# A two-layer hybrid diffusion step on one core: constants loaded in two parts, the latent unit as float32r products, the sixth modulation group read before the gates

## The chip, the cores and the metric

The kernel runs on one core of one Trainium2 chip. The metric is the device time of one execution in microseconds (us), lower being better. TensorE (PE) multiplies matrices into eight PSUM banks, VectorE (DVE), ScalarE (ACT) and GpSimd (POOL) work element by element, and SyncE (SP) issues most of the DMA transfers. Each engine executes its own instructions in the order in which they were written and waits for the others through semaphores.

## What is computed

Two groups of 128 tokens (a context pass and a denoising step) go through two layers of width 1024. The two groups stand side by side as 256 columns. In a layer:

```python
sh1, sc1, g1, sh2, sc2, g2 = adaln_params(c, p['ada_w'], p['ada_b'])   # silu(c) @ ada_w + ada_b, 6 x 1024
h = modulate(x, p['norm1_w'], sh1, sc1)                                # rms_norm(x) * (1 + sc1) + sh1
q, k, v, g, gf, gb, u_conv, cq, ckv, krope = split_projection(h, p['w_in'])   # 1984 columns
mix = concat(gla_mixer(q, k, v, g, gf, gb), conformer_conv(u_conv), mla(cq, ckv, krope))
x = x + g1 * (mix @ p['w_out'])
x = x + g2 * hier_moe(modulate(x, p['norm2_w'], sh2, sc2), p)          # 32 experts, top 1 group, top 2 of it
```

The first layer computes its own six modulation vectors and, at its end, the first two (shift and scale) of the second layer.

## The kernel before

**The head.** SP loads xT (the tokens, features on partitions), then all constants (`cst`, L557), then eight 1 MiB blocks of modulation weights into `ada0` (L559). ACT and PE square and sum the features. PE multiplies each `ada0` block as it lands (`four_units`, L979) and turns the two results (L987). DVE makes shift and amplitude from them (L1556 to L1564). SP waits for the sixth `ada0` block and then issues the input weights into `ring`, a buffer of six slots: the latent unit `U_CKV` (128 x 1536: 128 latent columns, 32 of the rotary key and 32 of the gate inputs, for each of 8 slices of 128 features), then the units Q, K, CQ, A, B, V and G of 256 columns each. A slot is released when the work on it is done.

**The first norm.** Four pairs of feature slices are handled one after the other (`first_norm` on ACT and on DVE). For each pair ACT scales three of the four quarters of hT (L709) and DVE the fourth (L1495). ACT rounds the pair to float32r as `x_hi` (L720), DVE writes the rest as `x_lo` (L1513). The weights of each unit but the latent one are split in the same way: ACT copies the slot to `win_hi` (L701 for Q, L759 for the others), DVE writes `win_lo` (L1500 for Q, L1578 for the others). The two buffers of each kind are taken in turn, even units in buffer 0 and odd ones in buffer 1.

**The latent unit** (L1047 and L1048) multiplies the float32 weights in the ring with the float32 hT: for each of 8 slices one product of 128 output rows and one of 64, each of 256 columns. A pair of slices needs only hT of that pair. **The other units** (L1027) take three float32r products a slice: high by high, high by low and low by high, each 128x128 by 128x256. Each float32 product shows as two matmul instructions in the trace.

**The end of the mixing part.** After the output projection (L1264) PE computes the router's logits, modulation group 4 and the turned tokens, in the first layer also modulation group 5 (the sixth) into bank 7 (L979), then the positions of the chosen tokens (L1316 to L1320). PE turns the sixth group's rows (L987), and DVE reads them into `rawA` (L1592, in `modulation(5, B[7])`). DVE meanwhile ranks the experts, writes `tok_lo` (L1796) and the selection matrix `Sr` (L1811, `slot_sets`), and computes the gates (L1873 to L1880). Then PE gathers the tokens of the first eight experts in four pieces into banks 4 to 7 (L1331).

**The experts.** 47 tiles of 32 slots follow, 32 main ones with weights of three 1 MiB blocks each and 15 for spilled tokens, in four sets of buffers. Sets 0 and 1 lie in `ring`, sets 2 and 3 in `later`. SP issues a block when the tile that used the buffer four tiles before is done. In the first layer the experts in `ring` must wait for the modulation weights of groups 4 and 5 to be used up.

## Time and profile before

| what | value |
| --- | --- |
| runs | 911.99, 908.01, 911.51 us; median 911.51 us |
| the profiled execution | 909.8 us, of which 908.0 us is the span of its instructions |
| PE busy | 833.4 us (92%) |
| DVE busy | 418.1 us (46%) |
| ACT busy | 328.0 us (36%) |
| mean granted TensorE clock | 0.965 of full speed |
| DMA | 291 MB moved, 321 GB/s in the mean |

The profile comes from one execution. Times in it are us from the start of its span. A row of the timeline begins with the start and the length, and ends in square brackets with the idle time of the engine before it and what ended that. The granted clock is 1.00 at 2.4 GHz and 0.50 at 1.2 GHz.

### The profile page before, as it was taken

How to read it: one execution, taken by the hardware profiler on the slowest of the kernel's cores; microseconds unless marked ns; L12 is line 12 of the kernel's file. 1: busy time of each engine (PE TensorE's matmuls, PEld its weight loads, DVE VectorE, ACT ScalarE, POOL GpSimd, SP SyncE). 2: the span in 40 equal slices, each digit the busy share in tenths (PEclk: the TensorE clock that was granted, in tenths of full speed). 3: DMA queues.
4: the chain of work that ended last, by engine and by line, in shares of the span. 5: the costliest groups of instructions: out<-in, count | busy, mean ns of one | idle time of the engine just before them, and what ended most of it. 6: DMA issues, size and time to landing. Idle time of an engine off the chain costs nothing.

```text
span 908.0 us, 20611 instructions
## 1 busy us (share of the span) xinstructions
PE 833.4 (92%) x8888; PEld 579.3 (64%) x8888; DVE 418.1 (46%) x893; ACT 328.0 (36%) x722; POOL 137.9 (15%) x140
## 2 busy tenths in 40 slices
PE   5699989997959999999988998999799999999996
PEld 3299756875626666665554985678756566666554
DVE  1349988254303332222254798861753232323225
ACT  2457227142313232232345851451433233323332
POOL 0000100000302231224200002000012222222410
PEclk9799999998979999999998998999699999999998
DMA  9954945949999999999962457364599999999971
GB/s 374 420 225 137 392 186 217 380 178 395 424 417 414 414 414 414 415 412 414 385 258 105 175 210 294 147 257 160 243 361 369 410 415 410 415 415 410 411 283 47
DMA packets 66858, 291.02 MB, mean 321 GB/s; under 512 B 22084, under 2 KB 22564, under 8 KB 40656
## 3 DMA queue, kind: packets, MB, share of 16 engines
q1 hardware_dynamic: 47216, 279.28, 76.0%
q0 software_dynamic: 17728, 9.84, 3.6%
q8 instruction: 71, 1.16, 0.5%
q10 hardware_dynamic: 1824, 0.58, 0.3%
q14 instruction: 19, 0.16, 0.0%
HBM read 376.22 MB, written 1.47 MB: 416 GB/s over the span
## 4 chain that ended last, share of the span: by engine, by line
PE 78%; DMA 11%; DVE 6%; ACT 3%; SPq 1%; issue 1%; ACTq 0%; DVEq 0%
PE bank L1361 16%; PE bank L1027 9%; PE bank L1392 8%; PE bank L1404 7%; PE bank L1264 6%; DMA ring<-in_moe_w 5%; PE bank L1331 5%; PE bank L1372 5%; PE bank L979 4%; DMA later<-in_moe_w 3%; DMA ada<-in_ada 3%; PE bank L1145 2%; PE bank L1047 1%; PE bank L1434 1%; PE bank L1048 1%; PE bank L1168 1%
## 5 line engine op out<-in xcount | busy, mean ns | idle before, releaser
L1909 DVE TENSOR_TENSOR hid<-bank,act 128x64 f32<-128x64 f32 x94 | 21.1, 225 | 251.5 <-ACT act L937 251.5
L929 ACT ACTIVATE part<-bank 128x256 f32<-128x256 f32 x94 | 36.1, 384 | 187.0 <-PE bank L1361 186.8
L1404 PE MATMUL bank<-sT,hT 128*128 128x256 f32 (+1 forms) x384 | 101.8, 392 | 0.0
L1361 PE MATMUL bank<-later,hg 128*32 128x256 f32 x1536 | 94.1, 386 | 7.8 <-DMA later<-in_moe_w 6.2
L1361 PE MATMUL bank<-ring,hg 128*32 128x256 f32 x1472 | 90.5, 387 | 11.6 <-DMA ring<-in_moe_w 8.5
L1901 DVE COPY hT<-bank 32x256 f32<-32x256 f32 x188 | 78.0, 415 | 5.8 <-PE bank L1392 2.5
L1361 PEld LDWEIGHTS bank<-ring,hg 128*32 128x32 f32 x1472 | 44.3, 111 | 47.1 <-issue 12.2
L1361 PEld LDWEIGHTS bank<-later,hg 128*32 128x32 f32 x1536 | 45.8, 111 | 44.2 <-issue 11.2
L922 ACT ACTIVATE hT<-bank 32x256 f32<-32x256 f32 x188 | 70.9, 377 | 6.6 <-PE bank L1392 3.1
L1372 PEld LDWEIGHTS bank<-cst,part 128*128 128x128 f32 x376 | 49.0, 190 | 37.9 <-ACT part L929 26.3
L674 POOL DMA_INDIRECT ring<-in_moe_w,row_up x28 | 28.3, 1010 | 289.6 <-DVE row_down L1846 218.1
L1404 PEld LDWEIGHTS bank<-sT,hT 128*128 128x128 f32 (+1 forms) x384 | 66.4, 191 | 6.3 <-issue 0.8
L937 ACT ACTIVATE act<-bank 128x64 f32<-128x64 f32 x94 | 21.1, 224 | 132.9 <-PE bank L1372 132.9
L1331 PE MATMUL bank<-Sr,tok_hi 128*128 128x256 f32 x192 | 59.0, 337 | 4.7 <-DVE rawA L1592 2.9
L1372 PE MATMUL bank<-cst,part 128*128 128x64 f32 x376 | 61.7, 286 | 0.0
L1264 PE MATMUL bank<-mixT,ring 128*128 128x256 f32 x256 | 55.6, 379 | 0.0
L1027 PE MATMUL bank<-x_hi,win_hi 128*128 128x256 f32 x192 | 55.5, 289 | 0.0
L1027 PE MATMUL bank<-x_lo,win_hi 128*128 128x256 f32 x192 | 54.3, 283 | 0.0
L1027 PE MATMUL bank<-x_hi,win_lo 128*128 128x256 f32 x192 | 54.3, 283 | 0.0
L1392 PE MATMUL bank<-later,hid 128*32 128x256 f32 x768 | 50.5, 380 | 3.7 <-DVE hT L1901 3.0
L1682 DVE SCALAR_TENSOR_TENSOR acc<-zp,vecs,acc 128x256 f32<-128x256 f32 x120 | 52.8, 482 | 1.9
L1264 PEld LDWEIGHTS bank<-mixT,ring 128*128 128x128 f32 x256 | 48.5, 190 | 6.5
(316 smaller groups left out, 1433.8 us busy)
## 6 DMA issues: line engine op xcount, KB each, us to landing
later<-in_moe_w SPq DMA_DIRECT2D x96, 1024.0 KB, 11.0
ring<-in_moe_w SPq DMA_DIRECT2D x96, 1024.0 KB, 11.3
ring<-in_ada SPq DMA_DIRECT2D x40, 1024.0 KB, 7.7
ring<-in_win SPq DMA_DIRECT2D x14, 1024.0 KB, 8.6
ada<-in_ada SPq DMA_DIRECT2D x8, 1024.0 KB, 15.3
ring<-in_wout SPq DMA_DIRECT2D x8, 1024.0 KB, 6.8
ops<-in_ops POOLq DMA_DIRECT2D x2, 1616.5 KB, 13.9
ring<-in_win_ckv SPq DMA_DIRECT2D x2, 768.0 KB, 8.5
```

The lines of the kernel that those rows point to most:

```text
L922: ins = act.activation(yS[CAP * j:CAP * j + CAP, q % 2, c * 256:c * 256 + 256], B[5][CAP * c:CAP * c + CAP, 0:256], ACT.Copy)
L929: act.activation(part[:, par, :], B[4][:, 0:256], ACT.Copy).then_inc(part_ready.sem, 1)
L979: ins = pe.matmul(bank[CM * t:CM * t + CM, 0:256], condS[:, k, :], w[:, k % 2, t * 256:t * 256 + 256], start=(k == 0), stop=(k == KT - 1))
L1027: ins = pe.matmul(out, weights, moving, start=(k == 0 and j == 0), stop=(k == KT - 1 and j == 2))
L1264: ins = pe.matmul(B[WOUT_BANKS[u]][:, f * T:f * T + T], w[:, k, f * P:f * P + P], mixT[:, k, :], start=(k == 4 and f == 0), stop=(k == 1), ...
L1331: ins = pe.matmul(bank[:, (k % 2) * 256:(k % 2) * 256 + 256], tok[:, s, k, :], Sr[:, chunk % 2, s, :], start=(n == 0), stop=(n == 3))
L1361: ins = pe.matmul(B[4][CAP * c:CAP * c + CAP, 0:256], hg[:, buf, k + c % 2, c0:c0 + CAP], w[c // 2][:, (k + c % 2) * 256:(k + c % 2) * 256 ...
L1372: ins = pe.matmul(B[6][:, m * 2 * CAP:(m + 1) * 2 * CAP], part[:, i % 2, m * P:m * P + P], cst[:, C_SEL:C_SEL + 2 * CAP], start=True, stop ...
L1392: ins = pe.matmul(B[5][CAP * c:CAP * c + CAP, 0:256], hid[:, i % 2, m * CAP:m * CAP + CAP], w[:, m * D + c * 256:m * D + c * 256 + 256], s ...
L1404: ins = pe.matmul(B[r][:, j * T:j * T + T], yS[rows, q % 2, (2 * r + j) * P:(2 * r + j + 1) * P], sT[rows, q % 2, :], start=(q == 0 and j ...
L1682: ins = dve.scalar_tensor_tensor(acc[:, m, :, :], src, w, acc[:, m, :, :], ALU.mult, ALU.add)
L1901: ins = dve.tensor_copy(yS[CAP * j:CAP * j + CAP, q % 2, c * 256:c * 256 + 256], B[5][CAP * c:CAP * c + CAP, 0:256])
```

## The change

1. The constants are loaded in two parts. The identity and the ones (256 of 1692 columns) stay ahead of the modulation weights. The other 1436 columns follow behind the input weights of Q. PE, DVE and POOL wait for the second part before they first use it.
2. The latent unit is split into high and low parts, held in buffer 0 of `win_hi` and `win_lo`, and is computed as 48 float32r products instead of 16 float32 ones. It waits for x_hi and x_lo of each pair. The second product of a slice takes the last 128 of the 192 columns and not the last 64. Since unit K uses buffer 0 too, K's high copy now waits for the latent unit to be done (`u > 1`).
3. DVE reads the sixth modulation group right after the first selection matrix. PE waits for it before the fourth piece of the gathering and not before the first.

```diff
-            sp.dma_start(cst[:, :], a["consts"]).then_inc(cst_landed, 16)
+            sp.dma_start(cst[:, 0:C_BLK], a["consts"][:, 0:C_BLK]).then_inc(cst_landed, 16)
...
                 for u in range(WIN_UNITS - 1):
                     input_unit(u)
+                    if l == 0 and u == U_Q:
+                        sp.dma_start(cst[:, C_BLK:C_END], a["consts"][:, C_BLK:C_END]).then_inc(cst_landed, 16)
...
+            def latent_high(l):
+
+                g = win_at(U_CKV)
+                ring_wait(act, l, slot_at(g), g // RING + 1)
+                act.activation(win_hi[0][:, 0:KT * CKV_COLS], ring[:, slot_at(g), 0:KT * CKV_COLS], ACT.Copy).then_inc(ckv_hi_ready.sem, 1)
...
+            latent_high(0)
...
-                    if u > 2:
+                    if u > 1:
                         act.wait_ge(*unit_done.at(l, win_at(u - 2) + 1))
...
                 if l + 1 < L:
+                    latent_high(l + 1)
                     first_high(l + 1)
...
-                w = slot_of(U_CKV)[:, 0:KT * CKV_COLS].rearrange("p (k n) -> p k n", n=CKV_COLS)
+                w_hi, w_lo = (part[0][:, 0:KT * CKV_COLS].rearrange("p (k n) -> p k n", n=CKV_COLS) for part in (win_hi, win_lo))
+
+                def latent_products(k, w, x, last=False):
+                    pe.matmul(B[1][:, 0:T], w[:, k, 0:P], x[:, k, :], start=(k == 0 and w is w_hi and x is x_hi), stop=last, skip_group_check=True)
+                    return pe.matmul(B[1][:, T:2 * T], w[:, k, CKV_COLS - P:CKV_COLS], x[:, k, :], start=False, stop=last, skip_group_check=True)
+
+                pe.wait_ge(*ckv_hi_ready.at(l, 1))
                 for k in range(KT):
                     if k % 2 == 0:
-                        pe.wait_ge(*h_ready.at(l, k // 2 + 1))
-                        pe.wait_ge(*hd_ready.at(l, k // 2 + 1))
-                    pe.matmul(B[1][:, 0:T], w[:, k, 0:P], hT[:, k, :], start=(k == 0), stop=(k == KT - 1), skip_group_check=True)
-                    ins = pe.matmul(B[1][NOPE:P, T:2 * T], w[:, k, P:CKV_COLS], hT[:, k, :], start=False, stop=(k == KT - 1), skip_group_check=True)
+                        pe.wait_ge(*xhi_ready.at(l, k // 2 + 1))
+                        pe.wait_ge(*xlo_ready.at(l, k // 2 + 1))
+                    latent_products(k, w_hi, x_hi)
+                    latent_products(k, w_hi, x_lo)
+                pe.wait_ge(*ckv_lo_ready.at(l, 1))
+                for k in range(KT):
+                    ins = latent_products(k, w_lo, x_hi, k == KT - 1)
                 ins.then_inc(unit_done.sem, 1)
-                pe.wait_ge(*xlo_ready.at(l, 4))
                 input_unit(U_Q, B[6])
...
+                pe.wait_ge(cst_landed, 32)
                 pe.wait_ge(*la_ready.at(l, 1))
...
                 if next_units(l):
-                    pe.wait_ge(*mod_ready.at(l, 6))
+                    pe.wait_ge(*mod_ready.at(l, 5))
                 pe.wait_ge(*toklo_ready.at(l, 4))
                 pe.wait_ge(*sr_ready.at(l, 1))
                 for piece in range(PIECES):
+                    if piece == 3 and next_units(l):
+                        pe.wait_ge(*mod_ready.at(l, 6))
                     gathered(0, piece, B[4 + piece])
...
+            def latent_low(l):
+
+                dve.wait_ge(*ckv_hi_ready.at(l, 1))
+                dve.tensor_tensor(win_lo[0][:, 0:KT * CKV_COLS], ring[:, slot_at(win_at(U_CKV)), 0:KT * CKV_COLS],
+                                  win_hi[0][:, 0:KT * CKV_COLS].bitcast(F32), ALU.subtract).then_inc(ckv_lo_ready.sem, 1)
...
-                    if l == 0 and j == 3:
-                        first_low(l)
+                    if l == 0 and j == 1:
+                        latent_low(l)
+                first_low(l)
...
                 first_norm(l)
                 input_lo(U_K)
+                dve.wait_ge(cst_landed, 32)
...
                 slot_sets(0)
+                if next_units(l):
+                    modulation(5, B[7])
...
                 dve.wait_ge(*gate_ready.at(l, 1))
-                if next_units(l):
-                    modulation(5, B[7])
...
                 if l + 1 < L:
-                    first_low(l + 1)
+                    latent_low(l + 1)
                 inverse_root(l, 2)
```

**DVE in the first norm of the first layer.** The rows before, from the first scaling of hT to the low part of unit K's weights:

```order
L1495 TENSOR_SCALAR hT<-hT,amp,modA 128x128 [waits hs_ready]
L1513 TENSOR_TENSOR x_lo<-hT,x_hi 128x512 [waits xhi_ready]
L1495 TENSOR_SCALAR hT<-hT,amp,modA 128x128 [waits hs_ready]
L1513 TENSOR_TENSOR x_lo<-hT,x_hi 128x512 [waits xhi_ready]
L1495 TENSOR_SCALAR hT<-hT,amp,modA 128x128 [waits hs_ready]
L1513 TENSOR_TENSOR x_lo<-hT,x_hi 128x512 [waits xhi_ready]
L1500 TENSOR_TENSOR win_lo<-ring,win_hi 128x2048 [waits winhi_ready]
L1513 TENSOR_TENSOR x_lo<-hT,x_hi 128x512 [waits xhi_ready]
L1578 TENSOR_TENSOR win_lo<-ring,win_hi 128x2048 [waits winhi_ready]
```

The same stretch in the changed kernel:

```order
L1519 TENSOR_SCALAR hT<-hT,amp,modA 128x128 [waits hs_ready]
L1543 TENSOR_TENSOR x_lo<-hT,x_hi 128x512 [waits xhi_ready]
L1524 TENSOR_TENSOR win_lo<-ring,win_hi 128x1536 [waits ckv_hi_ready]
L1519 TENSOR_SCALAR hT<-hT,amp,modA 128x128 [waits hs_ready]
L1543 TENSOR_TENSOR x_lo<-hT,x_hi 128x512 [waits xhi_ready]
L1519 TENSOR_SCALAR hT<-hT,amp,modA 128x128 [waits hs_ready]
L1543 TENSOR_TENSOR x_lo<-hT,x_hi 128x512 [waits xhi_ready] x2
L1524 TENSOR_TENSOR win_lo<-ring,win_hi 128x2048 [waits winhi_ready]
L1609 TENSOR_TENSOR win_lo<-ring,win_hi 128x2048 [waits winhi_ready]
```

The latent unit's low part is new behind the first x_lo, and unit Q's low part moved from ahead of the last x_lo to behind it. In the second layer it moved there too, from ahead of the whole norm, and the latent low part took its place.

**ACT behind the first norm of the first layer.** Before, from the last x_hi to the copy of unit Q's result:

```order
L720 ACTIVATE x_hi<-hT 128x512 [waits hd_ready,h_ready]
L759 ACTIVATE win_hi<-ring 128x2048 [waits ring_landed5]
L770 ACTIVATE raw_c<-bank 128x256 [waits unit_done]
L771 ACTIVATE kr<-bank 32x2x128
L773 ACTIVATE gfb<-bank 32x256
L775 ACTIVATE qT<-bank 128x2x2x128 [waits unit_done]
```

The same stretch in the changed kernel:

```order
L731 ACTIVATE x_hi<-hT 128x512 [waits hd_ready,h_ready]
L771 ACTIVATE win_hi<-ring 128x2048 [waits unit_done,ring_landed5]
L782 ACTIVATE raw_c<-bank 128x256 [waits unit_done]
L783 ACTIVATE kr<-bank 32x2x128
L785 ACTIVATE gfb<-bank 32x256
L787 ACTIVATE qT<-bank 128x2x2x128 [waits unit_done]
```

Nothing moved here, but unit K's high copy gained a wait for the latent unit, and the three copies of the latent unit's results stand behind it.

**DVE at the end of the first layer's routing.** Before, from the positions to the first copy of gathered tokens:

```order
L1811 TENSOR_TENSOR Sr<-pos,cst 128x512 [waits dve_chain]
L1871 TENSOR_REDUCE nspill<-spills 32x1
L1873 TENSOR_REDUCE rv<-rv 128x2 [waits rexp_ready]
L1874 TENSOR_TENSOR rv<-rv 128x16 [waits dve_chain]
L1875 TENSOR_REDUCE rv<-rv 128x2 [waits dve_chain]
L1876 TENSOR_TENSOR rv<-rv 128x2 [waits dve_chain]
L1877 RECIPROCAL rv<-rv 128x2 [waits dve_chain]
L1878 TENSOR_TENSOR rv<-rv 128x16 [waits dve_chain]
L1880 TENSOR_TENSOR gate<-rv 128x32 [waits dve_chain]
L1880 TENSOR_TENSOR gate<-rv 128x32
L1592 COPY rawA<-bank 128x16 [waits adaT_psum,gate_ready]
L1889 COPY hg<-bank 128x512 [waits hg_psum,out_stored]
```

The same stretch in the changed kernel:

```order
L1843 TENSOR_TENSOR Sr<-pos,cst 128x512 [waits dve_chain]
L1624 COPY rawA<-bank 128x16 [waits adaT_psum]
L1905 TENSOR_REDUCE nspill<-spills 32x1
L1907 TENSOR_REDUCE rv<-rv 128x2 [waits rexp_ready]
L1908 TENSOR_TENSOR rv<-rv 128x16 [waits dve_chain]
L1909 TENSOR_REDUCE rv<-rv 128x2 [waits dve_chain]
L1910 TENSOR_TENSOR rv<-rv 128x2 [waits dve_chain]
L1911 RECIPROCAL rv<-rv 128x2 [waits dve_chain]
L1912 TENSOR_TENSOR rv<-rv 128x16 [waits dve_chain]
L1914 TENSOR_TENSOR gate<-rv 128x32 [waits dve_chain]
L1914 TENSOR_TENSOR gate<-rv 128x32
L1921 COPY hg<-bank 128x512 [waits hg_psum,out_stored,gate_ready]
```

The copy of the sixth group (rawA) moved from behind the gates to right behind the selection matrix.

## Rows read from the trace of the kernel before

**Rows 1.** Page, the chain that ended last, share of the span by engine.

```profile
PE 78%; DMA 11%; DVE 6%; ACT 3%; SPq 1%; issue 1%; ACTq 0%; DVEq 0%
```

**Rows 2.** Chain in order of time, whole span (start us, us, what).

```profile
5.98 23.49 DMA ada<-in_ada
29.51 1.93 PE bank L979 x16
...
46.33 5.95 PE bank L1027 x48
```

**Rows 3.** DMA, 0 to 80 us: GB/s in 40 slices; an issue, KB, us to landing.

```profile
GB/s 16 237 421 432 422 434 422 430 426 438 414 438 410 422 429 431 424 429 440 413 371 419 385 90 389 422 410 279 12 41 356 127 33 291 209 70 311 147 0 0
...
cst<-in_consts SPq DMA_DIRECT2D x1, 846.0 KB, 6.9
```

**Rows 4.** Timeline, 0 to 75 us, first layer's norm and latent unit.

```profile
31.51 0.38 ACT L747 ACTIVATE xn<-bank 128x256 f32<-128x256 f32 x1 [11.61 <-PE bank L979]
...
33.77 1.26 ACT L709 ACTIVATE hT<-hT,modA,amp 128x128 f32<-128x128 f32 x3 [1.88 <-DVE hT L1495]
...
35.13 1.19 PE L1047 MATMUL bank<-hT,ring 128*128 128x256 f32 x2 [2.50 <-ACT hT L709]
...
35.73 0.69 DVE L1513 TENSOR_TENSOR x_lo<-hT,x_hi 128x512 fp32r<-128x512 f32 x1 [1.73 <-ACT x_hi L720]
...
40.23 0.70 PE L1047 MATMUL bank<-hT,ring 128*128 128x256 f32 x2
...
41.44 0.70 PE L1047 MATMUL bank<-hT,ring 128*128 128x256 f32 x2
...
41.77 2.28 DVE L1500 TENSOR_TENSOR win_lo<-ring,win_hi 128x2048 fp32r<-128x2048 f32 x1
...
42.31 0.63 ACT L720 ACTIVATE x_hi<-hT 128x512 fp32r<-128x512 f32 x1
...
42.85 1.90 ACT L759 ACTIVATE win_hi<-ring 128x2048 fp32r<-128x2048 f32 x1
```

**Rows 5.** Windows: length, PE, PEld, DVE, ACT, POOL busy, PEclk, DMA share, GB/s.

```profile
38.00:39.00 1.00, 1.00 (x4) 0.19 (x2) 0.49 (x2) 1.00 (x1) 0.00 (x0) 0.79 1.04 439
...
485.00:486.00 1.00, 1.00 (x4) 0.19 (x2) 0.00 (x0) 0.97 (x4) 0.00 (x0) 0.72 0.06 16
```

**Rows 6.** Timeline, 460 to 505 us, second layer's norm and latent unit.

```profile
480.05 1.19 PE L1047 MATMUL bank<-hT,ring 128*128 128x256 f32 x2 [5.37 <-ACT hT L709]
...
480.65 0.69 DVE L1513 TENSOR_TENSOR x_lo<-hT,x_hi 128x512 fp32r<-128x512 f32 x1 [1.13 <-ACT x_hi L720]
...
486.09 0.69 DVE L1513 TENSOR_TENSOR x_lo<-hT,x_hi 128x512 fp32r<-128x512 f32 x1 [1.12 <-ACT x_hi L720]
...
492.17 0.39 PE L1027 MATMUL bank<-x_hi,win_hi 128*128 128x256 f32 x1
```

**Rows 7.** Timeline, 183 to 222 us, PE and DVE at the end of routing.

```profile
203.98 0.44 PE L987 MATMUL bank<-cst,std 128*128 128x128 f32 x2
207.33 0.58 PE L1331 MATMUL bank<-Sr,tok_hi 128*128 128x256 f32 x1 [2.91 <-DVE rawA L1592]
...
207.93 0.42 PE L1331 MATMUL bank<-Sr,tok_hi 128*128 128x256 f32 x1
208.14 0.41 PE L1331 MATMUL bank<-Sr,tok_lo 128*128 128x256 f32 x1
...
204.89 0.69 DVE L1811 TENSOR_TENSOR Sr<-pos,cst 128x512 fp32r<-128x512 f32 x1
...
207.10 0.17 DVE L1592 COPY rawA<-bank 128x16 f32<-128x16 f32 x1
```

**Rows 8.** Waits of PE, 216 to 470 us (us in total, times, longest).

```profile
PE bank L1361 <- DMA ring<-in_moe_w: 8.5, 5, 4.5
PE bank L1361 <- DMA later<-in_moe_w: 6.2, 1, 6.2
```

**Rows 9.** Windows of 2 us, first expert tiles of the first layer (columns as rows 5).

```profile
218.00:220.00 2.00, 1.69 (x32) 0.78 (x24) 0.32 (x2) 1.86 (x4) 0.00 (x0) 1.00 0.89 322
```

More of the change, by code:

```diff
@@ L423, in build @@
         xlo_ready = signal("xlo_ready", 4)
+        ckv_hi_ready = signal("ckv_hi_ready")
+        ckv_lo_ready = signal("ckv_lo_ready")
         winhi_ready = signal("winhi_ready", WIN_UNITS - 1)
@@ L656, in _ @@
                 pool.wait_ge(*kd_ready.at(l, 1))
+                pool.wait_ge(cst_landed, 32)
                 pool.wait_ge(*qs_ready.at(l, 4))
```

## The prediction

> **What bounds the kernel.** I read the page's chain by engine first: TensorE holds 78% of it and DMA 11% [rows 1]. So time goes where PE's own order grows shorter or an idle gap of PE closes, and only where no transfer stands behind it. The chain in order of time gives three stretches. Up to 29.5 us it is the modulation weights, and PE multiplies the last block when it has landed [rows 2]. Through the layers it is PE. In the first layer's experts it changes between PE and the expert weights: PE waits 8.5 + 6.2 = 14.7 us for DMA there, six times [rows 8]. The same view of the second layer's experts (656 to 900 us) has no DMA in it, so what reaches the start of those experts early ends early. Then I read each changed stretch in the timeline, the granted clock in the windows, and the GB/s line of the head.
>
> **Constants in two parts.** 1436 of 1692 columns leave the queue ahead of the modulation weights: 1436 x 128 x 4 bytes = 0.735 MB. The slices of the head carry 414 to 440 GB/s [rows 3], so at 425 GB/s the last block lands 1.73 us earlier. PE's first work needs only the identity and the ones, which land earlier too. The second part goes behind Q's weights and ahead of K's. Those bytes were ahead of K before as well, so K, CQ, A and B land when they did, and K isn't copied before 42.85 us [rows 4]. The constants' own transfer took 6.9 us from issue to landing [rows 3]; even at three times that the second part, issued right behind Q's weights and before 25 us, is there at 46 us, and its first readers come behind Q's unit, later than 52 us. The cost of the second part is therefore nothing, and the term is **-1.73 us**. Its ends are 0 (if something other than bytes paced the blocks) and -1.8.
>
> **The latent unit, first layer.** In this paragraph I keep the clock of the trace before and take the 1.73 off only in the sum. Before, PE could start with hT of the first pair at 35.13 and took a slice in 41.44 - 40.23 = 1.21 us once its clock was up; it was bound by itself and reached Q at 46.33 [rows 2, 4]. Now 48 products cost 5.95/48 = 0.124 us each at the full clock [rows 2] and 208.14 - 207.93 = 0.21 us at half [rows 7]. That is 5.95 us instead of about 9.7, but they can't run before their data. ACT's order for x_hi stays: the last x_hi ends at 42.31 + 0.63 = 42.94 [rows 4]. Unit Q's low part (2.28 us) no longer stands ahead of the last x_lo, so that one is done at 42.94 + 0.04 + 0.69 = 43.67. Behind it remain the last pair's 8 high products and all 16 with the low weights, 24 in all. At the full clock that ends at 43.67 + 24 x 0.124 = 46.65, at half at 43.67 + 24 x 0.213 = 48.78. Each earlier pair gives PE 8 products, 1.7 us at half, and the pairs come at 36.42, about 39.1, 41.85 and 43.67, so PE idles between them until about 41.85. The clock was at half when the unit started at 35.13 and rose inside 38 to 39 us (mean 0.79, so at 38.4), 3.3 us after PE began to be busy without a gap; in the second layer it rose at 485.45 (mean 0.72), 5.4 us after 480.05 [rows 4, 5, 6]. I take the middle, 4.4 us after 41.85: 12 products at half, 12 at full, so the unit ends at 47.7, against 46.33. That is **+1.4 us**, with +0.3 (full clock) and +2.7 (half to the end and a little into Q) as ends. Unit Q's low part ends at 43.67 + 2.28 = 45.95 and is not what Q waits for.
>
> What the split adds elsewhere is covered. The latent high copy has 1536 columns, between 0.63 us at 512 and 1.90 at 2048, so 1.5 us [rows 4]; it sits in ACT's idle stretch from 31.89 to 33.77. The low part on DVE (between 0.69 and 2.28, so 1.75 us) sits behind the first x_lo, in 36.42 to 38.2, and the second x_lo ends at about 39.1 instead of 38.2. The new wait of K's high copy moves that copy from 42.85 to about 47.7; behind it on ACT are three copies (about 1.2 us), so PE has the gate inputs at 50.8 and needs them at Q's end, 53.7. DVE's low part of K ends at about 51.9, needed at 55.6. This cover of 2.9 us and more falls only if the latent unit ran late by itself.
>
> A rule speaks against this edit. The Trainium skill, "TensorE: Matmul & The Clock Gate", section "Loop structure matters more than you think", says that a loop which makes PE wait between matmuls lets it run cold, and that dense work keeps it warm. The rows on the rise of the clock agree; by that rule alone the first layer's term would be its upper end, +2.7.
>
> **The latent unit, second layer.** No weights are waited for here, and ACT's order again sets x_hi. The last x_lo ends at 486.09 + 0.69 = 486.78 [rows 6] and stays there. x_lo of the four pairs comes at 481.34, 483.15, 484.97 and 486.78, 1.81 us apart, and 8 products at half take 1.70: PE is busy nearly without a gap from 481.34. With a rise 3.3 to 5.4 us later (484.6 to 486.8) the last 24 run at the full clock: 486.78 + 2.98 = 489.76, against 492.17. That is -2.4; if the small gaps count and the rise comes at 488.3, -1.8; at half throughout 491.9, -0.3. I take **-2.3 us**. Q's low part now stands behind the last x_lo and ends at 486.78 + 2.28 = 489.06, 0.7 us before it is needed: this is what is late next, and it would cap the gain at 3.1. It is passed on whole, since the second layer's experts wait for no DMA.
>
> **The sixth group.** PE is ready at 203.98 + 0.44 = 204.4 and waited until 207.33 for rawA at 207.10. Its selection matrix is there at 204.89 + 0.69 = 205.58 [rows 7]. The gathering can start at 205.65, 1.68 us earlier; the copy of rawA (0.17 us) is done long before the fourth piece. But DMA is what this stretch of the first layer waits for: the expert weights in `ring` were released by the sixth group's products, which the edit doesn't move, and from there the queues are full until PE's waits of 14.7 us have been paid [rows 8]. PE would only wait 1.7 us longer. The one hole I find is a share of 0.89 in 218 to 220 us [rows 9], 0.11 x 2 = 0.2 us that an earlier issue of the fifth expert's weights can fill. Ends 0 and -4.1 (rival B below); I take the row, **-0.2 us**.
>
> **Sum.** -1.73 + 1.4 - 2.3 - 0.2 = -2.8 us. The profiled execution took 909.8 us (span 908.0 and 1.8 around it), so 907.0. It lay 1.7 us below the median of 911.51 shown, and the three runs spread over 4 us. On the scale of the median the forecast is 911.5 - 2.8 = **908.7 us**. That is 0.3%, and about 0.5% (4.6 us) is what a measurement of this kernel can tell from no change.
>
> **Rivals.**
> A. The clock is up early in both latent units. If bursts of 8 products are enough to raise it, the first layer costs +0.3 and the second gains 2.4: -1.73 + 0.3 - 2.4 - 0.2 = -4.0, so 907.5. For it: PE is busy 60% of the time from 36.4 us. Against it: before, each rise came behind gapless work.
> B. The sixth group's gain arrives. If the first layer's experts follow PE's start and not the transfers, 1.68 us arrive, and if the clock doesn't fall in the shortened gap (1.2 us instead of 2.9), up to 26 products save 0.09 us each, 2.4 more: -2.6 - 4.1 = -6.7, or -4.3 without the clock. So 904.8 to 907.2. Against it: the waits for DMA.
> C. Slower. The place is the latent unit of the first layer. If PE's bursts leave the clock at half in both latent units, the first costs +2.7 and the second gains only 0.3, and if the modulation weights are paced by something other than bytes the head gives nothing: +2.4, so 913.9; with the head's gain +0.7, 912.2. It decides where the two units together cost more than the 1.9 us that head and sixth group give. For it: in the first layer PE idles between the pairs. Against it: in the second the gaps are a tenth of a us.
> D. The split does nothing for time, since x_lo is late anyway: PE has no work left to hide. Then only the head is left: -1.7, 909.8. It needs both units to end where they did.
>
> **Chances.** Forecast 0.5, A 0.15, B 0.13, C 0.14, D 0.08. Faster by over 0.5% needs 4.6 us: most of B, half of A with the spread of runs, and a small part of the forecast, 0.24. Slower by over 0.5% is only C's far end with an unlucky median, 0.05. The rest, 0.71, is within 0.5%. The range goes from B's 904.8 to C's 912.2.
>
> **What would show it.** Last modulation block in the head at 27.8 us instead of 29.5. Latent unit of the first layer: clock at half past 40 us, Q's first product at 47.7 - 1.7 = 46.0 us, so at about the same time as before. Second layer: 3 us and no more between the last x_lo and Q. The gathering starts right behind the first selection matrix, and PE's DMA waits in the first layer's experts grow from 14.7 to about 16.2 us. The forecast is wrong if the end of the first layer's experts moves by more than 1.5 us against Q's start of that layer, if the clock in the first latent unit rises before 40 us, or if unit K's copy makes PE wait behind Q.

## The result and the profile after

| | before | after |
|---|---|---|
| median of 7 runs, us | 910.17 (908.01 to 912.45) | 904.75 (903.43 to 906.66) |
| profiled execution, us (its span) | 909.8 (908.0) | 904.49 (902.7) |

The ratio is 0.9938, with a 95% interval of 0.9921 to 0.9954. The change makes the kernel 0.62% faster, 5.6 us, where 2.8 us were forecast; the spans of the two profiled executions differ by 5.3 us. The forecast time, 908.7 us, stood on the median of 911.51 us of three runs; over seven runs the kernel before has 910.17. So of the 4.0 us between 908.7 and 904.75, 1.3 come from that scale and not from the change. In the new kernel the same statements have other line numbers: modulation products L992, latent unit L1058 and L1059, float32r units L1040, gathering L1353, first expert products L1385.

The page after, its first line and the chain that ended last, answers to [rows 1]:

```profile
span 902.7 us, 20683 instructions
PE 77%; DMA 11%; DVE 7%; ACT 3%; SPq 1%; issue 1%; ACTq 0%; DVEq 0%
```

The chain in order of time (start, duration, what) answers to [rows 2]:

```profile
6.05 21.62 DMA ada<-in_ada
27.71 1.93 PE bank L992 x16
45.69 5.76 PE bank L1040 x48
```

The last block of modulation weights is multiplied at 27.71 instead of 29.51. Unit Q starts at about the same time as before (its first record is at 45.52): 1.8 us have come in the head and 1.1 of them have gone again in the latent unit.

Timeline after, latent unit of the first layer (start, duration, engine, line, operation, tiles; in brackets the idle time before and what ended it), answers to [rows 4]:

```profile
31.97 1.26 ACT L720 ACTIVATE hT<-hT,modA,amp 128x128 f32<-128x128 f32 x3 [0.51 <-DVE hT L1519]
...
34.77 0.55 PE L1058 MATMUL bank<-x_hi,win_hi 128*128 128x256 f32 x1 [3.93 <-DVE x_lo L1543]
...
37.29 0.55 PE L1058 MATMUL bank<-x_hi,win_hi 128*128 128x256 f32 x1 [0.48 <-DVE x_lo L1543]
...
40.20 0.55 PE L1058 MATMUL bank<-x_hi,win_hi 128*128 128x256 f32 x1 [0.86 <-DVE x_lo L1543]
...
41.18 0.69 DVE L1543 TENSOR_TENSOR x_lo<-hT,x_hi 128x512 fp32r<-128x512 f32 x1 [1.12 <-ACT x_hi L731]
...
41.79 2.28 DVE L1530 TENSOR_TENSOR win_lo<-ring,win_hi 128x2048 fp32r<-128x2048 f32 x1
...
43.01 0.39 PE L1058 MATMUL bank<-x_hi,win_hi 128*128 128x256 f32 x1
...
43.23 0.30 PE L1059 MATMUL bank<-x_hi,win_hi 128*128 128x256 f32 x1
...
45.52 0.28 PE L1040 MATMUL bank<-x_hi,win_hi 128*128 128x256 f32 x1
...
45.78 1.92 ACT L771 ACTIVATE win_hi<-ring 128x2048 fp32r<-128x2048 f32 x1 [4.64 <-PE bank L1059]
```

PE works in bursts of 8 products and waits for x_lo ahead of the second and the third; the fourth burst follows the third without a gap. A product takes 0.41 us until 43.0 and 0.28 from 43.4 on. The windows of that time (length; busy PE, PEld, DVE, ACT, POOL; granted clock, DMA share, GB/s) put the rise at 43.26, because 0.87 is the mean of a quarter at a half and three quarters at one:

```profile
42.00:43.00 1.00, 1.00 (x6) 1.00 (x5) 1.00 (x1) 0.00 (x0) 0.00 (x0) 0.50 1.00 418
43.00:44.00 1.00, 1.00 (x10) 1.00 (x9) 1.00 (x1) 0.00 (x0) 0.00 (x0) 0.87 1.03 426
```

Timeline after, second layer, answers to [rows 6]:

```profile
478.81 0.55 PE L1058 MATMUL bank<-x_hi,win_hi 128*128 128x256 f32 x1 [6.80 <-DVE x_lo L1543]
...
483.43 0.69 DVE L1543 TENSOR_TENSOR x_lo<-hT,x_hi 128x512 fp32r<-128x512 f32 x1 [1.12 <-ACT x_hi L731]
...
484.04 2.29 DVE L1530 TENSOR_TENSOR win_lo<-ring,win_hi 128x2048 fp32r<-128x2048 f32 x1
...
487.21 0.28 PE L1040 MATMUL bank<-x_hi,win_hi 128*128 128x256 f32 x1
```

From the end of the last x_lo (484.12) to Q it is 3.1 us; before it was 492.17 - 486.78 = 5.4.

Timeline after, end of routing, PE and then DVE, answers to [rows 7]:

```profile
203.03 0.44 PE L1000 MATMUL bank<-cst,std 128*128 128x128 f32 x2
...
204.78 0.36 PE L1353 MATMUL bank<-Sr,tok_hi 128*128 128x256 f32 x1 [1.31 <-DVE rawA L1624]
...
204.97 0.28 PE L1353 MATMUL bank<-Sr,tok_lo 128*128 128x256 f32 x1
205.09 0.28 PE L1353 MATMUL bank<-Sr,tok_hi 128*128 128x256 f32 x1
...
209.58 1.93 PE L1385 MATMUL bank<-later,hg 128*32 128x256 f32 x32 [0.78 <-ACT hg L925]
```

```profile
203.94 0.69 DVE L1843 TENSOR_TENSOR Sr<-pos,cst 128x512 fp32r<-128x512 f32 x1
...
204.55 0.17 DVE L1624 COPY rawA<-bank 128x16 f32<-128x16 f32 x1
```

The gathering starts 0.15 us behind the selection matrix (PE had idled 1.3 us, not 2.9), and its products stand 0.12 us apart from the first on: the clock has not fallen. PE's waits after, 211 to 468 us (total, times, longest), answer to [rows 8]:

```profile
PE bank L1385 <- DMA ring<-in_moe_w: 7.9, 5, 3.3
PE bank L1385 <- DMA later<-in_moe_w: 5.3, 2, 4.8
```

They became 13.2 us, not 16.2. To compare stages, I took eight points that both traces have and subtracted one from the next (us). "First scaling" is ACT's first hT of the layer, "first tok_lo" is DVE's first row that writes `tok_lo`, and "first residual" is DVE's first row that adds the experts' result to xT:

| stretch | before | after | change |
|---|---|---|---|
| start to first scaling of hT, first layer | 33.77 | 31.97 | -1.80 |
| from there to Q's first product | 12.49 | 13.55 | +1.06 |
| Q to the first tok_lo (end of routing) | 155.65 | 155.43 | -0.22 |
| first tok_lo to the first residual after the experts | 266.70 | 264.99 | -1.71 |
| from there to first scaling of hT, second layer | 10.08 | 10.08 | 0 |
| from there to Q's first product | 13.48 | 11.19 | -2.29 |
| Q to the first gathering product | 158.13 | 157.86 | -0.27 |
| from there to the residual after the experts | 243.38 | 243.30 | -0.08 |

The changes add up to -5.3 us. The three terms on head and latent units came as forecast, within 0.4 us each. The sixth group gave 1.7 us where 0.2 were forecast.

### The profile page after: what moved, and what is told of

It reads as the page before. It is cut to its first block, busy times and chain, and to the rows that moved or that the text cites. A ratio compares the mean times of both kernels' runs of the same rounds, so it can differ in the third digit from the quotient of the medians.

```text
span 902.7 us, 20683 instructions
## 1 busy us (share of the span) xinstructions
PE 828.3 (92%) x8920; PEld 586.2 (65%) x8920; DVE 421.5 (47%) x895; ACT 330.7 (37%) x724; POOL 138.2 (15%) x140
## 4 chain that ended last, share of the span: by engine, by line
PE 77%; DMA 11%; DVE 7%; ACT 3%; SPq 1%; issue 1%; ACTq 0%; DVEq 0%
PE bank L1385 16%; PE bank L1040 9%; PE bank L1416 8%; PE bank L1428 7%; PE bank L1286 6%; DMA ring<-in_moe_w 5%; PE bank L1353 5%; PE bank L1396 5%; PE bank L992 4%; DMA later<-in_moe_w 4%; DMA ada<-in_ada 2%; PE bank L1167 2%; PE bank L1458 1%; PE bank L1190 1%; PE bank L1461 1%; DVE xT L1571 1%
## 5 line engine op out<-in xcount | busy, mean ns | idle before, releaser
L1385 PE MATMUL bank<-later,hg 128*32 128x256 f32 x1536 | 94.4, 387 | 6.9 <-DMA later<-in_moe_w 5.3
L1385 PE MATMUL bank<-ring,hg 128*32 128x256 f32 x1472 | 89.9, 385 | 11.0 <-DMA ring<-in_moe_w 7.9
L1385 PEld LDWEIGHTS bank<-later,hg 128*32 128x32 f32 x1536 | 45.8, 111 | 43.5 <-issue 10.9
L1385 PEld LDWEIGHTS bank<-ring,hg 128*32 128x32 f32 x1472 | 44.1, 110 | 46.0 <-issue 11.6
L1353 PE MATMUL bank<-Sr,tok_hi 128*128 128x256 f32 x192 | 57.6, 331 | 3.1 <-DVE Sr L1843 1.7
L1040 PE MATMUL bank<-x_hi,win_hi 128*128 128x256 f32 x192 | 55.3, 288 | 0.0
L1040 PE MATMUL bank<-x_lo,win_hi 128*128 128x256 f32 x192 | 54.3, 283 | 0.0
L1040 PE MATMUL bank<-x_hi,win_lo 128*128 128x256 f32 x192 | 54.3, 283 | 0.0
```

The costliest lines, as they stand in the source:

```text
L1040: ins = pe.matmul(out, weights, moving, start=(k == 0 and j == 0), stop=(k == KT - 1 and j == 2))
L1353: ins = pe.matmul(bank[:, (k % 2) * 256:(k % 2) * 256 + 256], tok[:, s, k, :], Sr[:, chunk % 2, s, :], start=(n == 0), stop=(n == 3))
L1385: ins = pe.matmul(B[4][CAP * c:CAP * c + CAP, 0:256], hg[:, buf, k + c % 2, c0:c0 + CAP], w[c // 2][:, (k + c % 2) * 256:(k + c % 2) * 256 ...
```

## The experiments

Ratios are to the kernel before, measured on the same chip, with 95% intervals.

**One part at a time.** Three kernels take one part each of the diff shown above: `e1_constants` the two loads and the waits for the second, `e2_latent` the latent unit, `e3_sixth` the modulation's last group (mod_ready and its place on DVE).

> Only the constants in two parts, the rest as before. Theory H (each part acts by itself; the part of the gain that was not forecast comes from the sixth group through holes in the expert transfers): the last modulation block lands 1.75 us earlier, Q's first product comes at 44.5 us instead of 46.3, and the whole gains 1.8 us. Theory X (the unforecast gain comes from the constants, for example through better placed transfers in the first layer): 3 us or more.

> Only the latent unit in float32r products. H: first layer, Q's first product at 47.3 us instead of 46.3 (1.0 later), second layer 2.2 earlier counted from that layer's norm, together with 0.4 of small gains in the mixing parts -1.6 us. My forecast of these two terms was +1.4 and -2.3, so -0.9. Under theory X' (the latent unit carries the unforecast gain) -3 us or more.

> Only the sixth group read before the gates. My forecast: -0.2 us. H: the gathering starts 1.7 us earlier and runs at the full clock, the first expert tile starts 3.9 us earlier, and of these 1.4 to 1.7 us arrive at the end of the first layer's experts, because the GB/s of 218 to 226 us no longer fall to 320. Theory P (the experts of the first layer follow PE and not the transfers): -3.9 us arrive.

| | ratio | interval | span, us | what moved against the trace of before, us |
|---|---|---|---|---|
| e1_constants | 0.9977 | 0.9963 to 0.9991 | 907.3 | head -1.8; Q to tok_lo +1.0 |
| e2_latent | 0.9970 | 0.9952 to 0.9988 | 908.1 | latent +2.4 in layer 1, -2.3 in layer 2 |
| e3_sixth | 0.9975 | 0.9958 to 0.9992 | 905.0 | tok_lo to residual -1.7 |

Each part alone makes the kernel faster, by 2.1 to 2.7 us. The product of the three ratios is 0.9922, at the lower end of the interval of the whole change (0.9921 to 0.9954). In the traces each part alone moves its own stretch as it does in the kernel after: the head by -1.8, the second layer's latent unit by -2.3, the stretch behind tok_lo by -1.7. So nothing speaks against the parts simply adding, though the ratios alone couldn't show it to better than a few us. The intervals of `e1_constants` and `e2_latent` reach up to 3.4 and 4.4 us, so what speaks against theories X and X' is the traces and not the ratios. The third alone, which was to be worth almost nothing, is worth as much as each of the others.

The second one also shows why its expectation is hard to read in one execution. In this execution the clock rose at 48.3, which is 14.4 us after the first scaling of hT; with the whole change it was 43.3, or 11.3 us after it, though PE had the same bursts to work on:

```profile
47.00:48.00 1.00, 1.00 (x7) 1.00 (x6) 0.00 (x0) 0.00 (x0) 0.00 (x0) 0.50 0.04 16
48.00:49.00 1.00, 1.00 (x9) 1.00 (x9) 0.00 (x0) 0.00 (x0) 0.00 (x0) 0.85 0.00 0
```

That is the +2.4, near the far end of the prediction's term, while the median over its runs gained 2.7 us. The first layer's term is thus no one number. Eight traces have one of the two codes: from the first scaling to Q the old one (before, `e1_constants`, `e3_sixth`, `e5_warm`) took 12.49, 12.52, 12.62 and 13.31 us, the new one (after, `e6_late6`, `e7_late11`, `e2_latent`) 13.55, 14.06, 14.15 and 14.91. The means differ by 1.4.

**Where the sixth group's gain comes from.** PE's first expert tile starts 3.9 us earlier after tok_lo (8.63 instead of 12.54), of which 1.7 arrive. Two theories stood: transfers that had been late (holes in the queues right behind the start of the experts are filled), and the clock (PE does the gathering at full speed, and that is passed on). The windows of 2 us, before (the first is in [rows 9]):

```profile
222.00:224.00 2.00, 1.79 (x32) 0.79 (x27) 1.90 (x8) 1.27 (x4) 0.00 (x0) 1.00 1.13 320
224.00:226.00 2.00, 0.69 (x15) 0.50 (x16) 1.95 (x9) 0.24 (x1) 0.78 (x1) 1.00 0.83 328
```

and after:

```profile
218.00:220.00 2.00, 0.92 (x20) 0.26 (x9) 1.92 (x11) 0.67 (x2) 0.00 (x0) 1.00 1.02 432
...
222.00:224.00 2.00, 1.96 (x25) 1.47 (x28) 1.56 (x5) 0.98 (x3) 0.98 (x1) 1.00 1.03 420
224.00:226.00 2.00, 2.00 (x40) 0.88 (x32) 0.87 (x2) 0.38 (x1) 0.00 (x0) 1.00 1.02 422
```

Before, three windows carry 322, 320 and 328 GB/s, where the neighbours have 414 to 434. Against 421 that is (99 + 101 + 93) GB/s x 2 us = 0.59 MB, or 1.4 us of transfer. In one of them the share of busy DMA engines is 1.13, so the share doesn't tell it. After, all stand at 416 to 432. A window below the usual rate is called a hole from here on.

To tell the theories apart, three kernels shift PE alone. `e5_warm` is the kernel before with idle time of PE filled; the wait for the sixth group stays:

```diff
+                pe.wait_ge(*toklo_ready.at(l, 4))
+                if l == 0:
+                    for _ in range(6):
+                        pe.matmul(B[0][:, 0:T], ones, cst[:, 0:256], start=True, stop=True)
                 if next_units(l):
                     pe.wait_ge(*mod_ready.at(l, 6))
-                pe.wait_ge(*toklo_ready.at(l, 4))
```

`e6_late6` and `e7_late11` are the kernel after with 6 or 11 such products behind the gathering, which delay the experts; for 6:

```diff
                     gathered(0, piece, B[4 + piece])
+                if l == 0:
+                    for _ in range(6):
+                        pe.matmul(B[0][:, 0:T], ones, cst[:, 0:256], start=True, stop=True)
```

> The kernel before with 6 extra float32 matmuls of 256 columns (2.6 us, into a bank that nothing reads) while PE waits for the sixth group in the first layer. The gathering still starts when rawA is read. Theory H (holes): the clock stays up, the gathering takes 4.0 us instead of 6.4, the first expert tile starts 2.4 us earlier, the transfers' holes close in part, and 1 to 1.4 us arrive at the end of the first layer's experts. If the early start of the gathering is what counts and not when the experts begin: nothing.

> The changed kernel with 6 extra matmuls (2.6 us) between the gathering and the first expert tile of the first layer. H (holes): the first tile is still 1.3 us ahead of before when counted from tok_lo, and the first layer's experts end less than 0.5 us later than in the changed kernel. P (the experts follow PE): 2.6 us later.

> The changed kernel with 11 extra matmuls (4.7 us) at the same place. H: the first tile now starts 0.8 us later than before when counted from tok_lo, the holes are as before or larger, and the first layer's experts end 1.7 to 2.5 us later than in the changed kernel. P: 4.7 us later.

| | ratio | interval | tok_lo to first tile | tok_lo to residual | GB/s, 30 us from tok_lo |
|---|---|---|---|---|---|
| before | 1 | | 12.54 | 266.70 | 386 |
| e1_constants | 0.9977 | 0.9963 to 0.9991 | 12.59 | 266.32 | 390 |
| e2_latent | 0.9970 | 0.9952 to 0.9988 | 12.50 | 266.47 | 389 |
| e7_late11 | 0.9986 | 0.9968 to 1.0004 | 12.53 | 268.74 | 389 |
| e6_late6 | 0.9958 | 0.9944 to 0.9973 | 10.36 | 264.96 | 408 |
| e5_warm | 0.9985 | 0.9966 to 1.0003 | 10.25 | 264.98 | 406 |
| e3_sixth | 0.9975 | 0.9958 to 0.9992 | 8.63 | 264.98 | 407 |
| after | 0.9938 | 0.9921 to 0.9954 | 8.63 | 264.99 | 406 |

The column of the stage's length has two levels. Where the first expert tile starts 10.4 us or less behind tok_lo, it is 264.96 to 264.99, whether the tile is at 8.6, 10.25 or 10.4 (and 265.02 and 264.97 at 10.1 and 8.7 in the two kernels below): there the transfers pace the stage and PE's head start is lost. At 12.5 it is 1.3 to 3.8 us more. So of 3.9 us that PE is early, the last 1.7 are worth nothing, and the first 2.2 carry the whole gain; where between 10.4 and 12.5 it ends, no run shows. The gain is 1.3 to 1.7 us, as one takes `e1_constants`, `e2_latent` or before for the old level.

The bytes have the same two levels. In the 30 us from tok_lo the four late kernels moved 386 to 390 GB/s, the others 406 to 408 (the two kernels below 407 each). 20 GB/s over 30 us are 0.6 MB, or 1.4 us at 421 GB/s. Before, and in `e5_warm`, which has only PE's idle time filled:

```profile
201.91:231.91 30.00, 24.40 (x290) 16.82 (x280) 16.59 (x57) 9.19 (x21) 2.32 (x2) 0.89 0.98 386
```

```profile
203.72:233.72 30.00, 27.26 (x326) 18.59 (x320) 17.84 (x60) 10.58 (x25) 3.33 (x4) 1.00 0.99 406
```

The granted clock doesn't sort the kernels that way: in these 30 us it is 1.00 in `e7_late11`, which is late, and 0.94 in `e4_interleaved`, which is not, and from 214 to 468 us it is 0.98 before and 0.97 after. `e5_warm` reaches the low level with the old wait and all the old code; it has no hole (windows of this kernel):

```profile
222.00:224.00 2.00, 1.30 (x26) 0.52 (x16) 1.90 (x11) 1.03 (x3) 0.00 (x0) 1.00 1.05 442
```

`e7_late11`, in which the clock stays up and only the start of the experts is late, gets its holes back:

```profile
218.00:220.00 2.00, 1.64 (x36) 0.76 (x32) 0.39 (x3) 1.86 (x4) 0.00 (x0) 1.00 0.96 365
...
222.00:224.00 2.00, 1.69 (x32) 0.78 (x24) 1.90 (x8) 1.27 (x4) 0.00 (x0) 1.00 1.01 340
224.00:226.00 2.00, 0.79 (x16) 0.50 (x16) 1.95 (x9) 0.14 (x1) 0.88 (x1) 1.00 0.94 354
```

So the gain is one of transfers that are issued in time, and the clock of the gathering matters only because it brings PE there: in `e5_warm` by a gathering at full speed. The slots that PE's first tiles release are those of the next experts' weights (the fifth expert's are issued at 211.57 instead of 216.44; counted from tok_lo that is 14.5 to 14.6 us in the four late kernels, 10.6 to 12.4 in the other six), and if PE comes 2 us late, the queues run low until it has released them.

One number is out of line: `e7_late11` should be near the 266.3 to 266.7 of the others at 12.5 and is 2 us above; it ends 3.8 us later than the kernel after, where its expectation had 1.7 to 2.5. (The added products also delayed the first tile by less than their own time, 1.7 and 3.9 us instead of 2.6 and 4.7.) Its last wait for weights tells why:

```profile
422.71 2.76 PE L1388 MATMUL bank<-ring,hg 128*32 128x256 f32 x32 [2.20 <-DMA ring<-in_moe_w]
```

The tile behind that wait starts 220.9 us after tok_lo, against 220.5 for its like in the kernel before (422.38) and 218.8 in the kernel after (419.75): up to there the delay costs 2.1 us over the kernel after, as the holes say. But here the waiting comes in one piece of 2.20 us (in the other two it is split, 1.2 and 1.4 us at the longest), and the clock falls behind it:

```profile
420.00:430.00 10.00, 7.80 (x87) 4.09 (x89) 1.95 (x6) 2.05 (x6) 2.71 (x3) 0.83 1.03 408
```

A mean of 0.83 over 10 us is 3.4 us at half, or 1.7 us of work lost, and no transfer is waited for after that. From this tile to the residual it takes 47.8 us instead of 46.2.

The ratio of `e5_warm`, 0.9985 or 1.4 us, fits its 1.7 us, but its interval holds no change as well. Its span is 907.1 against 908.0, although the stage gave 1.7: mixing in the first layer and its latent unit took 1.8 us longer in that execution, and the second layer's latent unit 0.7 less, in code that is the same. `e6_late6` has 0.9958 where the kernel after has 0.9938; the intervals overlap, and the stage took the same time in both traces, so the ratios neither show nor exclude that its delay cost something. The two levels rest on one trace of each of ten kernels, not on the ratios.

**A better order of the latent unit.** `e4_interleaved` is the kernel after, but the products with the low weights of a pair follow its high ones, so that PE has 12 products for each pair instead of 8 and nothing is left to the end. DVE makes Q's low part one step earlier in the first layer:

```diff
                     latent_products(k, w_hi, x_lo)
-                pe.wait_ge(*ckv_lo_ready.at(l, 1))
-                for k in range(KT):
-                    ins = latent_products(k, w_lo, x_hi, k == KT - 1)
+                    if k == 1:
+                        pe.wait_ge(*ckv_lo_ready.at(l, 1))
+                    if k % 2:
+                        for kk in (k - 1, k):
+                            ins = latent_products(kk, w_lo, x_hi, kk == KT - 1)
...
                         latent_low(l)
-                first_low(l)
+                    if l == 0 and j == 2:
+                        first_low(l)
+                if l > 0:
+                    first_low(l)
```

> The changed kernel, but each pair's products with the low weights follow right behind its high products, so that 12 and not 24 products stand behind the last x_lo, and in the first layer Q's low part goes into DVE's idle stretch before the third x_lo. If the latent unit's length behind the last x_lo is what the first layer paid: Q's first product at 43.3 us instead of 45.5, second layer 0.5 us earlier, so 2.7 us faster than the changed kernel, 8 us faster than the kernel before. If the clock stays at half longer because PE idles at other places: 1 us of it only.

Measured: ratio 0.9903, interval 0.9887 to 0.9918, so 8.8 us faster than the kernel before, and the lowest ratio here. From the first scaling to Q it takes 11.82 us in the first layer (13.55 in the kernel after, 12.49 before). Its PE has no gap between the first two pairs, and the clock is up before the third:

```profile
34.85 0.55 PE L1058 MATMUL bank<-x_hi,win_hi 128*128 128x256 f32 x1 [3.93 <-DVE x_lo L1545]
...
36.70 0.41 PE L1058 MATMUL bank<-x_hi,win_lo 128*128 128x256 f32 x1
...
39.26 0.36 PE L1058 MATMUL bank<-x_hi,win_lo 128*128 128x256 f32 x1
39.45 0.28 PE L1059 MATMUL bank<-x_hi,win_lo 128*128 128x256 f32 x1
...
40.94 0.35 PE L1058 MATMUL bank<-x_hi,win_hi 128*128 128x256 f32 x1 [0.97 <-DVE x_lo L1545]
```

The rise at 39.4 is 4.5 us after 34.85, close to the 4.4 us that the prediction took for gapless work; in the four traces with the order of the kernel after it came at 43.3, 44.4, 44.8 and 48.3. In the second layer the new order gives nothing over the kernel after (11.17 us against 11.19), where 0.5 us were expected. So of the 3.2 us by which its span is shorter (899.5 against 902.7), the latent units explain 1.75. The rest is differences in code that is the same, above all in the second layer's mixing and experts (156.71 and 242.76 us instead of 157.86 and 243.30), and stays open.

**Keeping the clock up everywhere.** `e8_hot` is `e4_interleaved` with products whose result nobody reads in PE's gaps before the latent units and in routing:

```diff
+                if l + 1 < L:
+                    for _ in range(14):
+                        pe.matmul(B[5][:, 0:T], ones, cst[:, 0:256], start=True, stop=True)
```

and, in the same form, 4 in the head, 1, 2 and 1 in the second layer's routing, 3 behind the last tok_lo of both layers.

> The interleaved kernel with extra matmuls in PE's idle stretches: 4 behind the head's transposes, 14 ahead of the second layer's norm, 1 + 2 + 1 between the turned tokens of the second layer, 3 ahead of each layer's gathering. If the clock is what the latent units and the gatherings pay for: first layer 0.5 us, second layer's latent unit 0.8 us, second layer's gathering 2.5 us, so 3.8 us faster than the interleaved kernel. If the extra matmuls only fill PE's queue and the clock does not stay up: 0 to 1 us slower than it.

Measured: ratio 0.9916, interval 0.9893 to 0.9938, no better than `e4_interleaved`. The second latent unit did what was expected: 10.37 us from first scaling to Q, 0.8 less, at the full clock throughout. The other two places failed. In the first layer the clock was up from 31.0 us, PE was therefore done with each pair early and idle for longer, 0.92 to 1.39 us busy in a window of 2, and the clock fell at 41.2, just as the last 24 products came:

```profile
40.00:41.00 1.00, 0.00 (x0) 0.00 (x0) 0.94 (x3) 0.97 (x3) 0.00 (x0) 1.00 1.01 409
41.00:42.00 1.00, 0.92 (x5) 0.95 (x6) 0.58 (x1) 0.39 (x1) 0.00 (x0) 0.59 1.06 442
...
44.00:45.00 1.00, 1.00 (x8) 1.00 (x8) 0.00 (x0) 0.00 (x0) 0.00 (x0) 0.70 0.98 410
```

Q came 13.3 us after the first scaling, against 11.8. In the second layer's routing, filler in four places didn't keep the clock up, and from the gathering to the first tile 0.3 of the 2.5 us expected came (6.52 us instead of 6.84). PE waited 1.3 us twice, and the clock was down when the gathering came and until 648.7:

```profile
642.00:644.00 2.00, 1.19 (x3) 1.01 (x4) 1.93 (x7) 0.00 (x0) 0.00 (x0) 0.50 0.30 117
...
648.00:650.00 2.00, 2.00 (x16) 2.00 (x16) 0.28 (x1) 0.60 (x1) 0.00 (x0) 0.81 0.00 0
```

The filler had a price there too. Its three products behind tok_lo ran at half and were in the way: the gathering began 4.90 us behind the second layer's first tok_lo, against 3.74 in `e4_interleaved` and in the kernel before:

```profile
642.82 2.93 PE L1374 MATMUL bank<-cst 128*128 128x256 f32 x6 [1.32 <-DVE tok_lo L1849]
```

## Why the prediction was wrong

**Constants, -1.73: right.** 27.71 against 29.51, -1.80, and 2.1 us (0.8 to 3.4) alone. (The slices of the head in [rows 3] go from 410 and not from 414 GB/s; at 410 the term would be -1.79.) The last modulation block came at 27.8, as it said, and nothing waited for the second part.

**Latent unit, first layer, +1.4: right within its size.** +1.06 in the profiled execution, +2.4 in another, +1.4 between the means of four traces each; all lie inside +0.3 to +2.7. PE's bursts were 8 products with gaps of 0.5 and 0.9 us ahead of the second and the third, the clock was at half past 40 us, and the last x_lo was done at 41.87, as worked out (43.67 - 1.73 = 41.94). The clock rose at 43.3, which is 3.1 us after the last gap of any length (40.20); the prediction had 4.4 us after the pairs are close (46.25 - 1.73 = 44.5). K's copy waited for the latent unit's end, as it said, and Q's products hid it.

**Latent unit, second layer, -2.3: right,** -2.29, by the same steps: 24 products at full clock behind the last x_lo, and the clock up at about 483.6, 4.8 us after 478.81. It was passed on whole. The size is partly luck: the four traces with the new code have 11.19 us from the first scaling to Q, those with the old one 13.48, 13.69, 12.55 and 12.75, so other pairs would give 1.4 to 2.5. One reading behind it was off: a mean of 0.72 puts the rise before at 485.56, not 485.45, so 5.5 us after 480.05 and not 5.4, which leaves the middle at 4.4.

**Sixth group, -0.2: this step failed.** The measured term is -1.71. Up to PE's start the working held: the gathering began right behind its selection matrix. The failing step is that PE would "only wait 1.7 us longer", with "the one hole" of 0.11 x 2 = 0.2 us. Its premise was that behind the release of `ring` "the queues are full". They were not: the four kernels in which PE starts late moved 386 to 390 GB/s in the 30 us from tok_lo, the others 406 to 408. Two readings were wrong in it. The hole was sized by the share of busy DMA engines, 0.89, where the bytes in the same row say 322 instead of 421 GB/s, which is 0.47 us and not 0.22. And only that one window was read: two more have lost about as much, one of them at a share of 1.13. From the bytes of three windows the term would have been -1.4, the forecast 907.5. Rival B, at 904.8 the nearest to the median of 904.75, owes that to luck. Its term for the sixth group was -4.1 with the clock up, as it was, or -1.68 without. Its reason was that the experts follow PE's start, and they do so for at most the first 2.2 of 3.9 us. That its 1.68 equals the measured 1.71 is chance (in `e5_warm` the gathering starts when it did before, and 1.7 us come all the same), and 1.3 us of its match come from the median on which the forecast stood. The prediction gave it 0.13.

The sign to look for was chosen badly as well. PE's DMA waits went down to 13.2 us, although PE began the experts 3.9 us earlier and their end came only 1.7 us earlier. In `e3_sixth`, whose stage is as long to 0.01 us, they are 16.0 us. Windows of 20 us, before:

```profile
230.00:250.00 20.00, 18.43 (x236) 12.83 (x232) 6.43 (x16) 6.65 (x18) 7.75 (x9) 1.00 1.02 424
250.00:270.00 20.00, 10.04 (x102) 5.41 (x106) 1.97 (x5) 1.96 (x5) 0.00 (x0) 0.76 1.01 413
```

and after:

```profile
230.00:250.00 20.00, 14.44 (x166) 9.65 (x156) 3.39 (x10) 4.65 (x13) 4.97 (x7) 0.91 1.02 416
250.00:270.00 20.00, 16.21 (x144) 9.79 (x143) 3.51 (x9) 3.10 (x10) 2.31 (x4) 0.74 1.02 424
```

After, PE is busy 30.7 us in these 40 instead of 28.5, with fewer products (310 records instead of 338) at a lower clock: part of the waiting is spent as slow work. The sum of waits can't show by itself who paces a stage; the end of the stage against a fixed point of its start can.

**What is left,** -0.22 in the first layer's mixing and -0.35 in the second layer behind Q, is less than what the same code differs by between executions here (155.4 to 156.6 us from Q to tok_lo), and I give it no cause.

**The rule of the skill.** The Trainium skill, "TensorE: Matmul & The Clock Gate", section "Loop structure matters more than you think", says that a loop with a long wait ahead of every matmul runs cold. The trace agrees with it in part: bursts with gaps of 0.5 to 0.9 us left the clock at half until 43.3 us; with 12 products for each pair it was up at 39.4, and that stretch took 1.7 us less. It does not stay cold to the end of the unit, +2.7, in the profiled execution; the run with the latent unit alone comes near that with +2.4.

## What to carry to other kernels

Size lost bandwidth by bytes, in every window of the stretch, and not by the busy share of the DMA engines. Where a stage is paced by transfers whose slots the compute engine releases, an earlier start of that engine is worth something until the queues are full, here at most the first 2.2 of 3.9 us: look for windows below the usual rate behind the start before the term is set to nothing. Where an engine gets its operands in bursts, give each burst all the products that it can have, rather than a second pass behind the last; here that gave 1.7 us in the first layer, in one trace, and nothing in the second.

## What the hardware showed that was not expected

The same bursts of PE raised the clock 11.3, 12.5, 12.7 and 14.4 us after the first scaling of hT in four traces, and the stretch to Q took 13.55, 14.06, 14.15 and 14.91 us: up to 1.4 us between executions of the same code. Behind gapless work the rise came 4.5 us (34.85 to 39.4), 5.9 us (642.8 to 648.7) and 3.5 us (41.1 to 44.6) later. A clock that is kept up too early can fall at the worst time: in `e8_hot` it fell at 41.2, ahead of 24 products that the cooler kernel ran at full speed. A gap of 1.3 us before the gathering left the clock up in the kernel after, and behind the same gap it fell in `e4_interleaved`, where the gathering's products took 0.41 us from 203.6 on. One wait of 2.20 us in the experts dropped it in `e7_late11`, one of 2.60 us (to 255.38) left it up in `e3_sixth`, whose clock is 1.00 from 250 to 260. So the length of a gap alone did not decide it. And a window with 1.13 of the DMA engines' time busy carried 320 GB/s, a quarter less than windows with 1.02.
